# Differential attention with two key tiles per step, one projection bank and a continuous projection stream

## The diff under test

The steps go by two: the scores of tiles i+2 and i+3 are made in four banks (0 to 3), two for each tile, with one signal per tile; ScalarE takes an exponential per bank as before, into four PT tiles instead of three; the value products of tiles i and i+1 come as one group in banks 4 to 6. The projections of pairs 1 to 3 are one stream with K, V and Q interleaved by blocks, without a flush between the pairs; they are given out in slots after the value products, with a budget per slot (`PORTIONS`), in which no second unit begins, and they have one bank, 7, while the attention steps last. A V unit is two tiles of 256 columns in one bank with one copy. A transposition takes a slot of its own. The other changes rename banks and counters to suit.

```diff
@@ -440,17 +440,13 @@
         self.n += 1
         return self.banks[self.n % len(self.banks)]
 
-    def emit(self, budget):
-        self.credit = min(self.credit, 8.0) + budget
+    def emit(self, budget, last=False):
+        self.credit = min(self.credit, 16.0) + budget
         while self.credit > 0:
             if self.now is None:
-                for u in self.between:
-                    yield "turn", u, self.bank()
-                    if u[0] == 7:
-                        self.units += [("O", u[1], mo) for mo in range(4)]
-                        self.units += [("N", u[1] - 1)] if u[1] else []
-                        self.units += [("O", u[1], mo) for mo in range(4, KD)]
-                self.between = []
+                if last:
+                    for st in self.turns():
+                        yield st
                 while self.units and self.units[0][0] == "end":
                     yield ("free",) + self.units.pop(0)[1:]
                 if not self.units:
@@ -466,12 +462,30 @@
             yield "mm", unit, k, bank
             self.credit -= 0.5 if unit[0] == "V" else 1.0
             self.now[2] += 1
-            if self.now[2] == KD:
+            if self.now[2] == (2 * KD if unit[0] == "V" else KD):
                 yield "done", unit, bank
                 self.now = None
 
+    def slot(self, budget):
+        self.credit = 0.0
+        left = 8
+        if self.now:
+            unit, _, k = self.now
+            left = 8 - (k // 2 if unit[0] == "V" else k)
+        for st in self.emit(min(budget, left)):
+            yield st
+
+    def turns(self, most=99):
+        for u in self.between[:most]:
+            yield "turn", u, self.bank()
+            if u[0] == 7:
+                self.units += [("O", u[1], mo) for mo in range(4)]
+                self.units += [("N", u[1] - 1)] if u[1] else []
+                self.units += [("O", u[1], mo) for mo in range(4, KD)]
+        self.between = self.between[most:]
+
     def flush(self):
-        for st in self.emit(1e9):
+        for st in self.emit(1e9, True):
             yield st
         self.credit = 0.0
 
...
+        units += [("Q", 0, tb, 0), ("Q", 0, tb, 1)] + ([("V", 0, 7)] if tb == 1 else [])
     units += [("end", "V", 0), ("end", "Q", 0)]
     f = Filler(units, [0, 1, 2, 3])
     for st in SUMS.after(f.flush()):
         yield st
 
 
-V_AFTER = {"K": (0, 2, 3, 3), "Q": (2, 2, 2, 2)}
-
-
 def next_units(p):
-
     out = []
-    t = 0
-    for kind in "KQ":
-        for tb in range(NTB):
-            out += [(kind, p, tb, 0), (kind, p, tb, 1)]
-            for _ in range(V_AFTER[kind][tb]):
-                out.append(("V", p, t))
-                t += 1
-        out.append(("end", kind, p))
+    for tb in range(NTB):
+        out += [("K", p, tb, 0), ("K", p, tb, 1)]
+        if tb == NTB - 1:
+            out.append(("end", "K", p))
+        out.append(("V", p, 2 * tb))
+        out += [("Q", p, tb, 0), ("Q", p, tb, 1)]
+        if tb == NTB - 1:
+            out.append(("end", "Q", p))
+        out.append(("V", p, 2 * tb + 1))
     out.append(("end", "V", p))
     return out
 
 
-OFFS = {'diff': 1, 'diff2': 1, 'sumsq': 2, 'root': 6, 'scale': 6, 'turn': 7}
-FILL = [(8.3, 1.95, 3.2), (7.5, 1.7, 1.5), (8.55, 1.2, 3.2), (4.0, 1.5, 1.5)]
+OFFS = {'diff': 1, 'diff2': 1, 'sumsq': 2, 'root': 5, 'scale': 5, 'turn': 8}
+PORTIONS = {2: (8, 8), 4: (4, 5, 3, 8), 6: (5, 4, 8, 8, 0, 8), 8: (8, 8, 5, 8, 8, 3, 8, 8)}
+LAST_PORTIONS = {2: (5, 8), 4: (4, 4, 4, 5), 6: (4, 8, 4, 8, 4, 8), 8: (8, 4, 8, 8, 0, 5, 4, 5)}
 
 
 def attn_order():
     yield ("ones1",)
     todo = []
-    f = Filler([], [6, 7])
+    f = Filler(next_units(1) + next_units(2) + next_units(3), [7])
     n = len(ASTEPS)
     yield "s", 0
-    for i in range(n):
+    yield "s", 1
+    for i in range(0, n, 2):
         p, hd, qb, kt = ASTEPS[i]
-        if i == 0 or ASTEPS[i - 1][0] != p:
-            if p + 1 < 4:
-                f.units += next_units(p + 1) if p + 1 < 3 else proj_units(3, [("K", range(NTB)), ("Q", range(NTB)), ("V", range(16))])
-            else:
-                for tb in range(NTB):
-                    yield "reload", tb
-        if i + 1 < n:
-            if ASTEPS[i + 1][0] != p:
-                for st in SUMS.after(f.flush()):
-                    yield st
-            yield "s", i + 1
-        for st in SUMS.after(f.emit(FILL[p][0 if kt == 0 else 2 if kt == 4 * qb + 3 else 1])):
-            yield st
-            if st == ("free", "Q", 3):
-                todo.append((i + 6, ("wo",)))
-            if st[0] == "rt":
-                todo += [(i + 3, step) for step in n2(5, st[2])]
-        if p == 3 and (hd, qb, kt) == (0, 2, 0):
+        if p == 3 and (i == 0 or ASTEPS[i - 1][0] != p):
+            for tb in range(NTB):
+                yield "reload", tb
+        if i + 2 < n:
+            yield "s", i + 2
+            yield "s", i + 3
+        if p == 3 and (hd, qb, kt) == (0, 3, 0):
             for m in FGROUPS[0]:
                 yield "win", 3, m
             for m in FGROUPS[0]:
                 yield "wout", 3, m
         yield "pv", i
-        for due, st in [t for t in todo if t[0] <= i]:
+        border = kt + 1 == 4 * qb + 3
+        if border:
+            h = 2 * p + hd
+            yield "copy", (h, qb)
+            todo += [(i + 1 + d, (name, (h, qb))) for name, d in OFFS.items()]
+        portion = (PORTIONS if p < 3 else LAST_PORTIONS)[2 * qb + 2][kt // 2]
+        due = [st for at, st in todo if at <= i + 1]
+        todo = [t for t in todo if t[0] > i + 1]
+        if f.between and f.now is None and not border:
+            for st in f.turns(1):
+                yield st
+        else:
+            for st in SUMS.after(f.slot(portion)):
+                yield st
+                if st == ("free", "Q", 3):
+                    todo.append((i + 3, ("wo",)))
+                if st[0] == "rt":
+                    todo += [(i + 4, step) for step in n2(5, st[2])]
+        for st in due:
             if st[0] == "turn":
                 f.between.append(st[1])
             else:
                 yield st
-        todo = [t for t in todo if t[0] > i]
-        if kt == 4 * qb + 3:
-            h = 2 * p + hd
-            yield "copy", (h, qb)
-            todo += [(i + d, (name, (h, qb))) for name, d in OFFS.items()]
+    f.banks = [7, 0, 1, 2, 3]
     rest = [st for due, st in todo]
     held, f.between = f.between, []
     late = []
...
 
-KQ = [(kind, p, tb) for p in range(4) for kind in "KQ" for tb in range(NTB)]
+KQ = [(kind, 0, tb) for kind in "KQ" for tb in range(NTB)] + [(kind, p, tb) for p in range(1, 4) for tb in range(NTB) for kind in "KQ"]
...
         QTB = [view(R2, 49280, BF16, (2, T)), view(R0, 49280, BF16, (2, T))]
-        PT = [view(R2, 57472 + i * 2048, BF16, (2, NB)) for i in range(3)]
+        PT = [view(R2, o, BF16, (2, NB)) for o in (57472, 59520, 61568, 71808)]
         TT4 = [view(R2, 63616 + i * 2048, F32, (NB,)) for i in range(5)]
         TT8 = TT4[:4] + [view(R2, 79936 + i * 2048, F32, (NB,)) for i in range(4)]
...
         WO = view(R2, 0, BF16, (KD, D))
-        PTR = {b: view(PSUM, b * 2048, BF16, (4, 128)) for b in (6, 7)}
+        PTR = {b: view(PSUM, b * 2048, BF16, (4, 128)) for b in (0, 1, 2, 3, 7)}
 
         xT_v = xT.rearrange("(c p) t -> p c t", p=128)
...
-                        t = unit[2]
-                        ins = matmul(PS(bank, 0, 256), XC[:, kc, t * 128:(t + 1) * 128], WP["V"][:, kc, :], kc == 0, kc == KD - 1)
+                        two, kv = divmod(kc, KD)
+                        t = 2 * unit[2] + two
+                        ins = matmul(PS(bank, 256 * two, 256 * two + 256), XC[:, kv, t * 128:(t + 1) * 128], WP["V"][:, kv, :],
+                                     kc == 0, kc == 2 * KD - 1, True)
                     elif kind == "O":
                         _, tb, mo = unit
                         ins = matmul(PS(bank), WO[:, kc, mo * 128:(mo + 1) * 128], OT[:, kc, ts(tb)], kc == 0, kc == KD - 1)
...
                         ins = matmul(PS(bank), WP[kind][:, kc, half * 128:(half + 1) * 128], src[:, kc, ts(tb)], kc == 0, kc == KD - 1)
-                    if kc == KD - 1:
+                    if kc == (2 * KD - 1 if kind == "V" else KD - 1):
                         ins.then_inc(*proj_ps.up(unit))
...
                 elif what == "pv":
                     i = st[1]
                     p, hd, qb, kt = ASTEPS[i]
                     b = (2 * p + hd, qb)
-                    j = kt - 4 * qb
-                    c0 = 128 * j if j > 0 else 0
-                    q.wait_ge(v_sb, ("V", p, kt))
+                    q.wait_ge(v_sb, ("V", p, kt // 2))
                     if kt == 0:
                         q.wait_ge(ones_set, p % 2)
-                        fill(3, o_lo, b)
-                        fill(4, o_hi, b)
+                        fill(4, o_lo, b)
                         fill(5, o_hi, b)
```

(79 more changed lines are left out.)

## What the kernel has to compute

```python
D_MODEL = 1024; SEQ = 2048; N_HEADS = 8; QK_DIM = 64; V_DIM = 128

def shared_kv(h, kv_norm, w_kv, cos, sin):
    kv = (rmsnorm(h, kv_norm) @ w_kv).reshape(bsz, seq_len, N_HEADS, 2 * QK_DIM + V_DIM)
    k1 = apply_rope(kv[..., :QK_DIM], cos, sin)
    k2 = apply_rope(kv[..., QK_DIM:2 * QK_DIM], cos, sin)
    v = kv[..., 2 * QK_DIM:]
    ...

def causal_diff_attention(q1, q2, k1, k2, v, lam):
    def one_block(args):
        ...
        s1 = jnp.einsum('bhqd,bhkd->bhqk', q1b, k1).astype(jnp.float32) * scale
        s2 = jnp.einsum('bhqd,bhkd->bhqk', q2b, k2).astype(jnp.float32) * scale
        p1 = jax.nn.softmax(jnp.where(mask, s1, neg), axis=-1)
        p2 = jax.nn.softmax(jnp.where(mask, s2, neg), axis=-1)
        p = (p1 - lam * p2).astype(v.dtype)
        return jnp.einsum('bhqk,bhkd->bhqd', p, v)
    ...

def diff_attn_layer(u, k1, k2, v, w_q, lam_params, subln_g, w_o, lambda_init, cos, sin):
    q = (u @ w_q).reshape(bsz, seq_len, N_HEADS, 2, QK_DIM)     # then rotated, as k
    ...
    o = causal_diff_attention(q1, q2, k1, k2, v, lam)
    o = rmsnorm(o, subln_g) * (1.0 - lambda_init)
    return o.reshape(bsz, seq_len, N_HEADS * V_DIM) @ w_o
```

## Baseline

| | |
|---|---|
| time, median of 3 runs | 2766.44 us (2765.51 to 2768.38) |
| profiled execution | 2768.61 us |
| its span, slowest core | 2767.1 us |
| TensorE busy | 2629.2 us (95%) |
| VectorE busy | 1335.6 us (48%) |
| ScalarE busy | 1004.3 us (36%) |
| GpSimd busy | 335.7 us (12%) |
| chain that ended last | TensorE 80%, ScalarE 8%, VectorE 6% |

### Its profile

The page is one execution under the profiler, slowest core; times in us unless marked ns, Lnnn a source line. Parts: engine busy times, 40 slices in busy tenths (PEclk is TensorE's granted clock), DMA queues, the critical chain, the costliest instruction groups (busy, mean ns, idle before and its releaser), DMA issues.

```text
span 2767.1 us, 34390 instructions; the slowest of 8 cores (2758.3 to 2767.1 us)
## 1 busy us (share of the span) xinstructions
PE 2629.2 (95%) x13868; PEld 1239.8 (45%) x13868; DVE 1335.6 (48%) x2268; ACT 1004.3 (36%) x1876; POOL 335.7 (12%) x661
## 2 busy tenths in 40 slices
PE   7999999778899999999999999899999999999997
PEld 2444444333334444444444444355545544444443
DVE  2423434677754324447342346565565544343356
ACT  4211014588941110142101115277877862101124
POOL 0000000154310000000000000322222200000000
PEclk9999999989999999999999999999999999999999
DMA  6331252200213311403223123411113502122203
GB/s 170 50 57 16 38 80 43 31 1 1 31 16 58 50 31 32 69 1 47 42 35 54 25 52 104 102 28 34 24 35 77 138 1 43 30 40 48 39 8 122
DMA packets 63071, 131.51 MB, mean 48 GB/s; under 512 B 7616, under 2 KB 19264, under 8 KB 62784
## 3 DMA queue, kind: packets, MB, share of 16 engines
q0 software_dynamic: 32272, 84.95, 19.8%
q1 hardware_dynamic: 30640, 44.37, 5.0%
HBM read 189.05 MB, written 16.78 MB: 74 GB/s over the span
## 4 chain that ended last, share of the span: by engine, by line
PE 80%; ACT 8%; DVE 6%; issue 2%; POOL 1%; DMA 1%; SPq 1%; DVEq 0%; ACTq 0%; POOLq 0%
PE ps L848 80%; ACT R L1011 6%; DVE R L1180 3%; ACT L1011 2%; DVE R L1183 2%; SPq L1568 1%; DVE R L1176 1%; DMA R<-R 1%; DMA R<-xT 0%; POOL R L1522 0%; POOL EC L1463 0%; DVE EC L1391 0%; POOL R L1492 0%; PE ps L1002 0%; ACT ps L1011 0%
## 5 line engine op out<-in xcount | busy, mean ns | idle before, releaser
L848 PE MATMUL ps<-R 128*128 128x512 bf16 (+4 forms) x13472 | 2570.8, 351 | 96.2 <-DVE R L1180 46.8
L848 PEld LDWEIGHTS ps<-R 128*128 128x128 bf16 (+1 forms) x13472 | 1205.2, 98 | 1435.0 <-issue 99.4
L1011 ACT ACTIVATE R<-ps 128x512 bf16<-128x512 f32 (+6 forms) x1149 | 569.9, 542 | 1591.7 <-PE ps L848 1585.8
L1183 DVE TENSOR_TENSOR R<-R,ps 128x512 bf16<-128x512 f32 x352 | 241.8, 687 | 913.1 <-ACT R L1011 912.2
L1180 DVE SCALAR_TENSOR_TENSOR R<-ps,R 128x512 f32<-128x512 f32 (+1 forms) x680 | 460.6, 684 | 179.2 <-PE ps L848 162.7
L1011 ACT ACTIVATE R<-R 128x512 bf16<-128x512 f32 (+2 forms) x357 | 203.2, 612 | 106.3 <-DVE R L1180 86.0
L1180 DVE SCALAR_TENSOR_TENSOR R<-R,EC 128x512 bf16<-128x512 f32 (+3 forms) x392 | 219.6, 619 | 33.4 <-ACT R L1011 32.3
L1424 POOL DMA_DIRECT2D R<-ffn_w_in x88 | 47.1, 537 | 1368.9 <-PE ps L848 1332.8
L1183 DVE TENSOR_TENSOR R<-ps,R 128x512 f32<-128x512 f32 x160 | 103.7, 684 | 114.5 <-PE ps L848 114.2
L1522 POOL TENSOR_TENSOR R<-R,EC 128x128 bf16<-128x128 bf16 x256 | 105.6, 429 | 326.7 <-ACT R L1011 323.5
L1180 DVE SCALAR_TENSOR_TENSOR R<-ps,EC,R 128x511 f32<-128x511 f32 (+3 forms) x128 | 94.1, 746 | 52.3 <-PE ps L848 37.0
(11 more groups left out here) (35 smaller groups left out, 209.4 us busy)
## 6 DMA issues: line engine op xcount, KB each, us to landing
R<-ffn_w_in POOLq DMA_DIRECT2D x88, 512.0 KB, 6.3
R<-ffn_w_out POOLq DMA_DIRECT2D x88, 256.0 KB, 10.6
h_spill<-R SPq DMA_DIRECT2D x4, 2048.0 KB, 11.7
R<-R SPq DMA_DIRECT2D x256, 32.0 KB, 1.9
R<-h_spill SPq DMA_DIRECT2D x4, 2048.0 KB, 19.9
R<-xT SPq DMA_DIRECT2D x3, 2048.0 KB, 11.2
outT<-R SPq DMA_DIRECT2D x6, 1024.0 KB, 4.1
R<-rg_w_in POOLq DMA_DIRECT2D x2, 2048.0 KB, 27.2
```

The lines of the kernel that those rows point to most:

```text
L848: return q.go(e.matmul(out, lhsT, rhs, start=first, stop=final, skip_group_check=shared))
L1011: return q.go(e.activation(out, in_, func, bias=bias, scale=scale))
L1183: return q.go(e.tensor_tensor(out, in0, in1, op))
```

## A guess before measuring

TensorE was taken to bound the attention stage, with ScalarE close behind. From 2766 us, 21 us of idle time and clock came off and 3 us for the single bank and V's weights went on: 2748 us, range 2730 to 2765.

## Measured

New time over old: 0.9897, so faster.

The changed kernel takes 2739.01 us as a median, against 2766.44 us first measured for the kernel before. Over the runs that were taken side by side the ratio is 0.9897 (95% interval 0.9877 to 0.9916), some 28 us. The profiled execution spans 2737.0 us on its slowest core, 2767.1 us before. The other cores' spans fell alike: the median of the first four went from 2759.2 to 2733.3 us. Some executions of every kernel ran with a lower granted clock on some cores and took longer; the times given here are of the others.

A forecast was written before the change was run, and what follows sets the result against it.

The forecast's parts named there:

- nothing was to be had from the work itself: Attention stage: value and projection columns stay, about 3,050 per key tile or 1.27 us, so only idle time and clock can gain.
- half of the idle time and of the clock, 21 us: TensorE from 1800 to 2280 us: half of 32 us idle and some 10 us of lower clock comes back, 21 us.
- what the stream is for: Head-pair handovers: the continuous stream of projections removes the flush, as part of the 21 us expected back.
- the charge of 3 us for the single bank and the weights of V: Projections: VectorE emptying the one bank between slots, and V weight reloads hidden behind only two projections, cost 3 us.
- The other side: Attention: each of 160 tile pairs waits 0.17 us for bank or exponentials, 27 us replacing 3, 2772 us; slower 0.13.

## Afterwards

### Why the time fell, and what the prediction had right and wrong

**The main cause.** TensorE computes the scores on 64 rows of its array, the two maps side by side, and all other products on 128 rows. Going over to 64 rows costs 0.096 us and coming back 0.09 to 0.10, by the starts of the matmuls in the trace. The kernel before did this for each of 320 key tiles, the changed one for each two: 637 changes of rows in the attention stage became 317, and their cost (count times price) went from 63.7 to 31.7 us; about 607 and 288 of them show the full cost in their own interval. The stage became 29.1 us shorter (475.0 to 445.9), and the kernel 28 us (ratio 0.9897). On a core with full records TensorE's busy time in the stage fell from 436.3 to 411.3 us and its idle time only from 38.5 to 35.8. With nothing but the second tile's scores split off again, the kernel took 2758 us in place of 2739. With one value product put between the two tiles' scores, which adds 254 changes and hardly moves anything, it took 2750, and TensorE's busy time in the stage rose by 18.9 us on that core. So the grouping is worth 11 to 20 us by what its undoing, in part or in whole, costs, and 32 by its own price; the difference lies in waits that shrink once TensorE is slower, those of its weight loads for ScalarE from 58 to 46 us in the second case. With the second tile split off the kernel has as many changes of rows as before, and its stage is still 9 us shorter (466.0 against 475.0): that much is left for the rest of the change, which wasn't taken apart further: four banks and four tiles of probabilities, one signal per tile, the slots, and value copies of two tiles.

**Right: the direction, and the time within the range.** 2748 us was predicted, between 2730 and 2765, with a chance of 0.79 for faster; 2739 was measured. As the next two points show, that it came so near was luck in the main.

**Wrong: that nothing was to be had from the work itself.** The prediction summed one key tile as 3,050 columns (its terms give 3,080), 1.27 us at the full clock, and from a good stretch it concluded that the columns were nearly the limit; the pace there is indeed 1.31 us per tile. Two errors cancelled. The two score products of 512 columns start 3 to 4 ns apart and take 0.22 us together, not 0.43. The 0.2 us that this leaves over were going in and out of the 64 rows. By the starts, one key tile is 8 x 0.057 of value products, 0.096 in, 0.003 from score to score, 0.319 from the scores to the next product (0.22 of scores, 0.10 out) and 2 x 0.216 of projections, 1.31 us. This step failed, and it hid the term that made the gain.

**Wrong: half of the idle time and of the clock, 21 us.** The prediction expected it mostly at the handovers of head pairs, where the old order flushed the projections. Between 1800 and 2280 us TensorE is idle for 33 us in both kernels on a core with full records, with a granted clock of 0.98 in both; over the stage itself the clock is 0.96 now and was 0.97. Within eight key tiles of the handovers all waits and slow clock together went from 15.7 to 14.2 us. The waits of the whole stage went from 70.5 to 71.3 us. The gain that was forecast for this step didn't come; another of like size did, the row changes, so that the total was near by chance.

**Half right: what the stream is for.** The prediction had the continuous stream gain by removing the flush at each handover. With the flush put back into the changed kernel the stage was 11.6 us longer (457.5 us), on a core with full records all of it near the handovers. The stream is needed beside the single projection bank, where a flush costs about 4 us at each of the three handovers, and isn't a gain over the kernel before with its two banks, whose waits near the handovers were 15.7 us against 14.2 now.

**Right: the charge of 3 us for the single bank and the weights of V.** In the changed kernel the waits of TensorE and its weight loads for VectorE's reads of the projections are 21 us on core 1, 17 before, and the weights of V are waited for once, for 0.7 us. (The time that the prediction allowed for reading the bank, 1.7 us of four scores and sixteen value products, again counted the scores one after the other; by the starts, row changes included, it is 1.5 us.) With scores by twos and one bank but the old order and no slots, these waits were 127 us, those for exponentials 174 us, and the kernel took 2908 us.

**The other side, partly seen.** The prediction's way to a slower kernel was that two tiles of scores come at once and wait for exponentials. They do: the weight loads' waits for ScalarE rose from 23 to 58 us on a core with full records. Shorter waits elsewhere balanced them, so that all waits and slow clock in the stage are 71.3 us, 70.5 before. How near this lies was shown when both tiles' scores were issued together eight or so value products later: no more changes of rows, but 28 us more waits, and 2768 us.

### What to carry to other kernels

Where products on half the rows of TensorE alternate with products on all of them, count the visits as well as the columns: each cost 0.20 us here, nearly as much as the pair of 512-column scores it was made for (0.22), so group them where PSUM banks allow; groups of two were tried here, larger ones weren't. Look at what the banks are taken from: with the same grouping and one projection bank, the old order took 2908 us and the new one 2739. And check a sum of columns against the starts of single matmuls before believing that the engine is at its limit: a busy time of 93% held 64 us of such changes, and the sum matched the pace by two errors of opposite sign.

### What the runs showed of the hardware that wasn't expected

- Two products on 64 rows each, in different halves of the array and different banks, started 3 to 4 ns apart and took about the time of one (0.222 to 0.224 us to the next pair, for 512 columns; 0.216 from one 512-column product on 128 rows to the next).
- A change between 64 and 128 rows cost 0.094 to 0.096 us in and 0.09 to 0.10 us out, no matter which product stood on the other side (129, 256 or 512 columns, or a transposition). In the profile it hides in the busy time of TensorE's matmuls, whose modelled ends reach over it; on the row of the weight loads it shows as a gap of 0.23 us ("issue") on the way back to 128 rows.
- Time that TensorE loses in such changes came back in part from its waits for other engines: 25.4 us of added changes made the stage only 10.8 us longer, and its weight loads waited 46 us for ScalarE in place of 58.
